# The first norm's modulation taken by channel quarters, as columns applied to a transposed x

### What is the reference?

```python
c_act = jax.nn.silu(c)                                   # (1, 1024)
mod = jnp.einsum('bd,de->be', c_act, w_ada[l]) + b_ada[l]  # w_ada is 1024 x 6144
shift_m, scale_m, gate_m, shift_f, scale_f, gate_f = [m[:, None, :] for m in jnp.split(mod, N_MOD, axis=-1)]
h = (_rms(x) * (1.0 + scale_m) + shift_m).astype(dt)
proj = jnp.einsum('bsd,de->bse', h, w_in[l])             # w_in is 1024 x 4104
# fq, fk, fv, f_og, f_logit, rq, rk, rv, r_gate are column ranges of proj, for two kinds of attention
x = x + gate_m * jnp.einsum('bse,ed->bsd', mixed, w_out[l])
h = (_rms(x) * (1.0 + scale_f) + shift_f).astype(dt)
u = jnp.square(jax.nn.relu(jnp.einsum('bsd,df->bsf', h, w_mlp_in[l])))
x = x + gate_f * jnp.einsum('bsf,fd->bsd', u, w_mlp_out[l])
```

### Which lines change?

The 16 first tiles of w_ada now come as four quarters of 256 channels, shift and scale together, each by two transfers, and all are added up on VectorE, two instructions to a tile. After each quarter TensorE turns the sums into columns (one value for each channel, channels on partitions). x is scaled by its own 1/rms and transposed once, ahead of the modulation; ScalarE then applies scale and shift as the column operands of an activation, quarter by quarter, once for the high part and once for the full value, and VectorE takes the difference. The first three blocks of w_in are done together, quarter by quarter, instead of the first two half by half. Block 2 gets banks of its own; the forget gate, the head norms and the first attention come some tiles later in the order, two kinds of copies (probs_out and cum_rows) go from VectorE to ScalarE, and the three w_ada tiles that followed tiles 8, 9 and 10 of w_in now follow tiles 21, 22 and 23. The diff, cut to its core:

```diff
 
-FIRST = [(0, 0), (0, 1), (1, 0), (1, 1), (0, 2), (0, 3), (1, 2), (1, 3)]
+FIRST_BLOCKS = 3
+FIRST = [(b, q) for q in range(BLK) for b in range(FIRST_BLOCKS)]
...
 
 ADA_ORDER = [1, 0, 2, 4, 3, 5]
 ADA_FIRST = 2 * KC
-ADA_PE = (4, 6, 15)
...
-ADA_AFTER = [8, 9, 10] + list(range(12, 21)) + list(range(24, 36))
+
+
+ADA_AFTER = list(range(12, 36))
...
 def raw_plan():
 
-    seq = [("ada", n) for n in range(KC)] + [("w", s) for s in range(4)] + [("ada", n) for n in range(KC, ADA_FIRST)]
+    seq = []
+    for g in range(BLK):
+        seq += [("ada", n) for n in range(4 * g, 4 * g + 4)]
+        seq += [("w", s) for s in range(FIRST_BLOCKS * g, FIRST_BLOCKS * (g + 1))]
     n = ADA_FIRST
-    for s in range(4, T_END):
+    for s in range(len(FIRST), T_END):
...
         def bank(pb, t):
 
-            return PJ[:, 2 * (pb % 2) + t, :]
+            if pb == 2:
+                return AT[:, 2 + t, :]
+            return PJ[:, 2 * (1 - pb if pb < 2 else pb % 2) + t, :]
...
             def fetch_ada(r):
                 n = RAW_SEQ[r][1]
-                rows = slice(n % KC * P, (n % KC + 1) * P)
                 if n < ADA_FIRST:
-                    fetch(r, dram["w_ada"][0, rows, 0:2 * D].rearrange("p (a b c) -> p a b c", a=2, b=2)[:, :, n // KC, :],
-                          lambda d: d.rearrange("p (a c) -> p a c", a=2))
+                    g, q = divmod(n, 4)
+                    slot_wait(r)
+                    for k in range(2):
+                        src = dram["w_ada"][0, P * (2 * q + k):P * (2 * q + k + 1), 0:2 * D].rearrange(
+                            "p (w g c) -> p w g c", w=2, g=BLK)[:, :, g, :]
+                        dst = raw_slot(r)[:, 512 * k:512 * (k + 1)].rearrange("p (w c) -> p w c", w=2)
+                        sp.dma_start(dst, src).then_inc(raw_full[r % RAW], 16)
                 else:
+                    rows = slice(n % KC * P, (n % KC + 1) * P)
                     col = ADA_ORDER[n // KC] * D
                     fetch(r, dram["w_ada"][0, rows, col:col + D])
 
...
-            for r in range(KC):
+            for t in range(NT):
+                sp.dma_start(x[:, t, :], dram["x"][0, rows_of(t), :]).then_inc(ld_x[t], 16)
+            for r in range(4):
                 fetch_ada(r)
...
-            act.dma_start(bada, dram["b_ada"][:, 0:2 * D]).then_inc(ld_bada, 16)
             act.dma_start(cst[:, 0:C_MIX], dram["const_c"][:, 0:C_MIX]).then_inc(ld_cst, 16)
-            for t in range(NT):
-                act.dma_start(x[:, t, :], dram["x"][0, rows_of(t), :]).then_inc(ld_x, 16)
+            act.wait_ge(acc_zero, 2)
+            for w in range(2):
+                act.dma_start(acc[0:1, 0:2 * D].rearrange("a (g w c) -> a g w c", g=BLK, w=2)[:, :, w, :],
+                              dram["b_ada"][:, w * D:(w + 1) * D].rearrange("a (g c) -> a g c", g=BLK)).then_inc(ld_bada, 16)
 
             act.wait_ge(ld_c, 16)
             nc.scalar.activation(cvec[:, 1, :], cvec[:, 0, :], ACT.Exp, scale=-1.0).then_inc(exp_c, 1)
...
-            act.wait_ge(ld_x, 16 * NT)
             for t in range(NT):
+                act.wait_ge(ld_x[t], 16)
                 nc.scalar.activation(kT[:, t * D:(t + 1) * D], x[:, t, :], ACT.Square,
                                      accum_out=stat[:, S_N1 + t:S_N1 + t + 1]).then_inc(sq_done, 1)
-            act.wait_ge(ld_cst, 16)
+            for t in range(NT):
+                act.wait_ge(rstd_ready, t + 1)
+                nc.scalar.activation(proj[:, t, 0:D], x[:, t, :], ACT.Copy,
+                                     scale=rstd[:, S_N1 + t:S_N1 + t + 1]).then_inc(xn_done, 1)
+            for q in range(4):
+                act.wait_ge(xt_tr, q + 1)
+                nc.scalar.activation(xT[:, 4 * (q % 2):4 * (q % 2) + 4, rows_of(q // 2)],
+                                     PJ[:, q, :].rearrange("p (c s) -> p c s", c=4), ACT.Copy).then_inc(xt_done, 1)
+            act.wait_ge(xt_done, 4)
+
+            def h_quarter(g):
+
+                act.wait_ge(modc_done, g + 1)
+                for k in (2 * g, 2 * g + 1):
+                    c = 2 * g + k
+                    how = dict(scale=modc[:, c + 2:c + 3], bias=modc[:, c:c + 1])
+                    nc.scalar.activation(hT_hi[:, k, :], xT[:, k, :], ACT.Identity, **how).then_inc(h0_hi, 1)
+                    if k >= 4:
+                        act.wait_ge(h0_lo, k - 3)
+                    nc.scalar.activation(pr[:, g % 2, S * (k % 2):S * (k % 2 + 1)], xT[:, k, :], ACT.Identity,
+                                         **how).then_inc(h0_32, 1)
+
+            hi_to(0)
+            h_quarter(0)
+            hi_to(2)
             nc.scalar.activation(identb[:, :], ident, ACT.Copy).then_inc(cast_done, 1)
             nc.scalar.activation(negb[:, :], cst[:, C_NEG:C_NEG + P], ACT.Copy).then_inc(cast_done, 1)
-            hi_to(0)
-            quarter_hi(0, 0)
-            hi_to(2)
-            quarter_hi(0, 1)
-            hi_to(3)
             act.dma_start(wsm[:, :, 0:8], dram["w_in"][0][:, FF_COL:FF_COL + 8].rearrange(
                 "(k p) n -> p k n", p=P)).then_inc(ld_sm, 16)
             act.dma_start(bfor[:, :], dram["b_forget"].broadcast_to([P, 8])).then_inc(ld_sm, 16)
@@ -681,10 +723,10 @@
                           allow_slow_non_contiguous=True).then_inc(ld_sm, 16)
...
             def minus_cum():
 
                 act.wait_ge(cum_mm, 1)
-                act.wait_ge(acc_zero, 3)
+                act.wait_ge(acc_zero, 4)
                 nc.scalar.activation(kT[64:72, :].rearrange("r (h s) -> r h s", h=8),
                                      AT[64:72, 1, 0:S].unsqueeze(1).broadcast_to([8, 8, S]), ACT.Copy,
                                      scale=-1.0).then_inc(cum_done, 1)
...
+            def probs_out(n):
+
+                act.wait_ge(at_tr, n + 1)
+                if n >= 2:
+                    act.wait_ge(at_pv, n - 1)
+                nc.scalar.activation(prT[:, n % 2, :], AT[:, 2, :], ACT.Copy).then_inc(at_trd, 1)
 
             def heads_out(f):
 
@@ -777,15 +834,17 @@
                 gate_ln([bank(b, t) for t in range(NT)], [proj[:, t, col:col + 512] for t in range(NT)])
 
             tiles(T_IN, T_OUT, {
-                4: [ff_turned], 5: [ff_logs, lambda: head_squares(0)], 7: [lambda: head_squares(1), minus_cum],
-                8: [lambda f=f: heads_out(f) for f in range(4)],
-                10: [lambda f=f: heads_out(f) for f in range(4, 8)],
-                11: [lambda: block_out(2, T_IN + 12, FV), lambda: exps(0)],
-                12: [lambda: exps(1)], 13: [lambda: exps(2)], 14: [lambda: exps(3), lambda: fox_squares(0)],
-                15: [lambda: exps(4)], 16: [lambda: exps(5)], 17: [lambda: hi_to(T_IN + 21), lambda: gates_ln(3, OG)],
-                18: [lambda: fox_squares(1)],
-                19: [lambda: gate_sig(0, proj[:, 0, OG:OG + 512]), lambda: gate_sig(1, proj[:, 1, OG:OG + 512])],
-                22: [lambda: turned_out(0), lambda: turned_out(1)], 23: [lambda: mod_row_out(2)],
+                9: [lambda: head_squares(0), ff_turned], 10: [lambda: head_squares(1), ff_logs],
+                11: [lambda: block_out(2, T_IN + 12, FV)], 12: [minus_cum, cum_rows],
+                13: [lambda f=f: heads_out(f) for f in range(4)],
...
+                14: [lambda f=f: heads_out(f) for f in range(4, 8)],
+                15: [lambda: exps(0)], 16: [lambda: probs_out(0), lambda: exps(1)],
+                17: [lambda: probs_out(1), lambda: exps(2), lambda: hi_to(T_IN + 21), lambda: gates_ln(3, OG)],
+                18: [lambda: probs_out(2), lambda: exps(3), lambda: fox_squares(0)],
+                19: [lambda: probs_out(3), lambda: exps(4), lambda: gate_sig(0, proj[:, 0, OG:OG + 512]),
+                     lambda: gate_sig(1, proj[:, 1, OG:OG + 512])],
+                20: [lambda: probs_out(4), lambda: exps(5)], 21: [lambda: probs_out(5)],
+                22: [lambda: turned_out(0), lambda: turned_out(1), lambda: fox_squares(1)], 23: [lambda: mod_row_out(2)],
                 26: [lambda: turned_out(2), lambda: turned_out(3), lambda: quarter_hi(1, 0), lambda: quarter_hi(1, 1)],
                 27: [lambda: block_out(6, T_IN + 28, RV)],
...
                            ALU.subtract).then_inc(raw_done, 1)
                     else:
-                        dve.wait_ge(raw_full[r % RAW], 16 * (r // RAW + 1))
+                        dve.wait_ge(raw_full[r % RAW], raw_full_at(r))
                         if last_ada[0] >= 0:
                             dve.wait_ge(raw_done, last_ada[0] + 1)
                         last_ada[0] = r
-                        if n in ADA_PE:
-                            dve.wait_ge(ada_mm, ADA_PE.index(n) + 1)
...
                         if n < ADA_FIRST:
-                            sums = acc[:, 0:2 * D].rearrange("p (a b c) -> p a b c", a=2, b=2)[:, :, n // KC, :]
-                            tile = raw_slot(r).rearrange("p (a c) -> p a c", a=2)
+                            g, q = divmod(n, 4)
```

(224 more changed lines are left out.)

42 lines of the change are left out of this document (15 added, 27 removed).

### What did one profiled run look like?

The page is one execution under the profiler, slowest core; times in us unless marked ns, Lnnn a source line. Parts: engine busy times, 40 slices in busy tenths (PEclk is TensorE's granted clock), DMA queues, the critical chain, the costliest instruction groups (busy, mean ns, idle before and its releaser), DMA issues.

```text
span 1040.1 us, 14910 instructions
## 1 busy us (share of the span) xinstructions
PE 978.8 (94%) x5630; PEld 825.4 (79%) x5630; DVE 658.2 (63%) x816; ACT 469.3 (45%) x698; POOL 52.9 (5%) x58
## 2 busy tenths in 40 slices
PE   4888999889999999999979999998999989999996
PEld 1567877689999987976679999996786779999995
DVE  4757798885554575455776554557555786565555
ACT  1255555554444544334425444542645725444440
POOL 2021110110000000000020000000000010000000
PEclk9998999999999999899999999999999999999998
DMA  9959867857566476311347465463552357556531
GB/s 288 303 132 299 220 182 245 291 179 269 164 204 198 161 263 156 102 61 61 103 138 253 165 202 200 163 201 120 171 157 98 106 167 250 187 173 200 193 122 41
DMA packets 105625, 186.94 MB, mean 180 GB/s; under 512 B 8433, under 2 KB 58625, under 8 KB 105553
## 3 DMA queue, kind: packets, MB, share of 16 engines
q1 hardware_dynamic: 100160, 176.28, 52.8%
q0 software_dynamic: 2592, 8.53, 3.0%
q10 hardware_dynamic: 2818, 1.40, 0.5%
HBM read 185.13 MB, written 1.05 MB: 179 GB/s over the span
## 4 chain that ended last, share of the span: by engine, by line
PE 77%; DVE 10%; issue 4%; ACT 4%; POOL 2%; DMA 1%; POOLq 0%; DVEq 0%; ACTq 0%
PE PJ L1710 13%; PE PJ L1712 13%; PE PJ L1711 13%; PE AT L1852 8%; PE AT L1851 8%; PE AT L1850 8%; DVE wlo L1029 2%; PE AT L1933 2%; POOL rstd L444 2%; DVE acc L1050 1%; ACT whi L556 1%; PE AT L1701 1%; PE AT L2217 1%; DMA raw<-in_w_out_dram 1%; DVE bn L1111 1%
## 5 line engine op out<-in xcount | busy, mean ns | idle before, releaser
L1850 PE MATMUL AT<-hT_hi,whi 128*128 128x256 f32 x720 | 203.8, 283 | 0.0
L1852 PE MATMUL AT<-hT_hi,wlo 128*128 128x256 f32 x720 | 203.8, 283 | 0.0
L1851 PE MATMUL AT<-hT_lo,whi 128*128 128x256 f32 x720 | 203.7, 283 | 0.0
L1029 DVE TENSOR_TENSOR wlo<-raw,whi 128x1024 fp32r<-128x1024 f32 x144 | 172.5, 1221 | 47.3 <-ACT whi L556 46.4
L1154 DVE TENSOR_TENSOR wlo<-raw,whi 128x1024 fp32r<-128x1024 f32 x144 | 169.8, 1221 | 32.2 <-ACT whi L614 31.5
L556 ACT ACTIVATE whi<-raw 128x1024 fp32r<-128x1024 f32 x144 | 146.3, 1054 | 57.6 <-DMA raw<-in_w_in_dram 37.5
L1710 PE MATMUL PJ<-whi,uhi 128*128 128x512 f32 x432 | 170.2, 394 | 1.5 <-DVE wlo L1029 0.9
L1711 PE MATMUL PJ<-wlo,uhi 128*128 128x512 f32 x432 | 168.6, 390 | 0.0
L1712 PE MATMUL PJ<-whi,ulo 128*128 128x512 f32 x432 | 168.2, 389 | 0.0
L614 ACT ACTIVATE whi<-raw 128x1024 fp32r<-128x1024 f32 x144 | 144.4, 1049 | 47.8 <-PE PJ L1712 43.9
L1710 PE MATMUL PJ<-whi,hT_hi 128*128 128x512 f32 (+1 forms) x336 | 140.5, 418 | 11.3 <-DVE hT_lo L1068 3.9
(11 more groups left out here) (292 smaller groups left out, 1052.2 us busy)
## 6 DMA issues: line engine op xcount, KB each, us to landing
raw<-in_mlp_w_dram SPq DMA_DIRECT2D x128, 512.0 KB, 4.8
raw<-in_w_ada_dram SPq DMA_DIRECT2D x48, 512.0 KB, 6.1
raw<-in_w_in_dram SPq DMA_DIRECT2D x32, 512.0 KB, 6.4
raw<-in_w_mlp_in_dram SPq DMA_DIRECT2D x32, 512.0 KB, 4.9
raw<-in_w_mlp_out_dram SPq DMA_DIRECT2D x32, 512.0 KB, 5.0
raw<-in_c_w_in_dram SPq DMA_DIRECT2D x24, 512.0 KB, 4.5
raw<-in_a_w_in_dram SPq DMA_DIRECT2D x12, 512.0 KB, 4.7
raw<-in_w_out_dram SPq DMA_DIRECT2D x8, 512.0 KB, 5.6
```

Of the source, the lines that this page charges most:

```text
L1029: tt(wlo[:, n % SPL, :], raw_slot(r), whi[:, n % SPL, :].bitcast(F32), ALU.subtract).then_inc(raw_done, 1)
L1850: mm(o, whi[:, s % SPL, c], hT_hi[:, k, :], start=first, stop=False, skip_group_check=True)
L1851: mm(o, whi[:, s % SPL, c], hT_lo[:, k, :], start=False, stop=False, skip_group_check=True)
L1852: ins = mm(o, wlo[:, s % SPL, c], hT_hi[:, k, :], start=False, stop=last, skip_group_check=True)
```

### How fast was the old version?

| quantity | before |
|---|---|
| median of 3 runs | 1045.06 us (1044.67 to 1045.13) |
| the profiled execution: its own time | 1041.88 us |
| the profiled execution: its span | 1040.1 us |
| TensorE matmul busy | 978.8 us, 94% of the span |
| VectorE busy | 658.2 us, 63% |
| ScalarE busy | 469.3 us, 45% |
| GpSimd busy | 52.9 us, 5% |
| mean granted clock of TensorE | 0.98 of full speed |
| chain that ended last | TensorE 77%, VectorE 10%, issue 4%, ScalarE 4%, GpSimd 2%, DMA 1% |

### What did the forecast say?

No single engine was taken to bound the kernel where the change acts. Tile twelve 26 us earlier, less about 7 us moved and new head-norm waits, additions and copies about cancelling, kept 11 us: 1034 us, range 1026 to 1042 us.

### What happened to the run time?

Run time stayed within half a per cent, down by 0.27%.

The changed kernel took 1041.58 us (median of 20 runs, 1038.29 to 1043.96) against 1043.78 us (median of 20 runs) for the kernel before, timed beside it. The ratio is 0.9973 with a 95% interval of 0.9962 to 0.9985: faster, by 2.2 us between the medians and 2.8 us by the ratio, and not by the 11 us forecast. The profiled execution has a span of 1039.9 us and a time of its own of 1041.78 us.

A forecast was written before the change was run, and what follows sets the result against it.

The forecast's parts named there:

- First matmul at 18 us, a quarter every 13 us: Start of the projections: first matmul at 18 us instead of 27.5 us, then each quarter about 13 us of VectorE work.
- Tile twelve done at 65 us, a lead of 26 us: Projections: last quarter starts at 57 us, twelfth tile ends near 65 us instead of 90.8 us, 26 us earlier.
- About 7 us of matmuls only moved: After tile twelve: head transposes and forget-gate matmuls, about 7 us, are not saved but come later.
- With new waits in the head norms I keep 11 us: Whole kernel: of the 26 us lead, after moved work and new head-norm waits, 11 us remain, giving 1034 us.
- the additions and the copies were to cancel: Later projection stage: 3.8 us of additions moved onto busy VectorE; copies given to ScalarE return about as much.
- VectorE's rate as the limit, the strongest way to a slower time: Tile twelve to out projection: VectorE (2.5 of 2.73 us per tile, plus attention) limits, 1049 us; slower overall 0.10.
- Transfers were taken as slack: Each quarter: 3.7 MB of transfers, 9.4 us, set beside about 13 us of VectorE work.
- the 3.8 us put down for them: Later stage, VectorE already busy 9.73 of 10 us: the moved additions of w_ada add 3.8 us there.

### Why the prediction had the direction and not the size

**Main cause.** (Tiles of w_in are counted from 0, so the twelfth is tile 11; the ring is the six raw slots that all weights come through; the cumulation is TensorE's running sum of the forget gate's logarithms.) The changed kernel leads by 20.4 us when the twelfth tile of the projection is done (70.4 us instead of 90.8 us), but part of this lead is work and waits put off: the kernel before had by then already done the cumulation, both head norms and the head transposes, and TensorE had waited 6.1 us among them. In the changed kernel these come in the next 25 us, as 6.6 us of matmuls and 7.2 us of idle TensorE, and 6.6 us of the lead are left at the first scores. Most of the idle time, 5.6 us, comes from the in-order VectorE: held by the two head norms and their square roots on GpSimd, it neither frees slots of the raw ring nor finishes the forget gate. That this hold is what keeps the gain small is shown by taking it away. With nothing changed but that each head norm is cut in two, so that VectorE works on the ring while the roots are taken, the ratio to the kernel before went from 0.9973 (0.9962 to 0.9985) to 0.9926 (0.9899 to 0.9953). With GpSimd's tables fetched later as well it was 0.9907 (0.9875 to 0.9939), 1035.2 us, where the later tables alone, timed beside it, gave 0.9969 (0.9948 to 0.9990), 1042.1 us.

The marks of one execution are known to some 3 us only: the changed kernel's first scores came at 95.1 us, and at 98.1 us in an execution of a kernel that is the same up to there (the copies of probabilities back on VectorE). Still, with whole head norms and the rest of the order ahead of the scores unchanged they came at 95.1, 95.2, 98.1 and 98.2 us in four executions, and with cut ones at 91.6 and 93.6 us.

**First matmul at 18 us, a quarter every 13 us.** Nearly right: 19.7 us, and 13.2 us a quarter. VectorE sets the pace there, as forecast: eight half additions take 6.47 us, three low parts 3.7 us, and TensorE stands at the low parts of h in each quarter.

**Tile twelve done at 65 us, a lead of 26 us.** Missed, by 5.4 us in the time and 5.6 us in the lead: 70.4 us and 20.4 us. The start took 1.7 us, the periods 0.7 us, and the last quarter 2.8 us, as it lasts 11.0 us (59.36 to 70.36 us) instead of the 8.2 us of its tiles, because the forget gate's 16 matmuls (62.3 to 64.3 us) and four small ones stand in it. The forecast had counted these among the work that only comes later, behind the mark.

**About 7 us of matmuls only moved.** Close in size. From 70.4 to 95.1 us TensorE was busy 17.46 us, of which four tiles are 10.9 us; the other 6.6 us are the cumulation and the head transposes, with what the half clock adds to them. What it left out is that waits move with this work: 6.1 us of them stood in the kernel before ahead of the same mark.

**"With new waits in the head norms I keep 11 us."** This sum is the step that failed. It was a lead of 26 us, less 7 us of moved matmuls, less some 8 us for waits that no row stood for; the additions and the copies were to cancel. Measured, it was 20.4 us, less 6.6 us, less 10.5 us, which leaves 3.3 us at the first MLP matmul. So two terms were mis-sized: the lead at tile twelve by 5.6 us and the waits by 2.5 us. From 70.4 to 95.1 us TensorE stood idle 7.2 us, 5.6 us of it at the cumulation. VectorE began the head norm of block 1 at 71.2 us and was out of it at 76.1 us; the input of the gate's last step was there at 73.0 us, the step ran at 78.7 us, behind the norm, an addition of w_ada and a low part. In the attention behind it the changed kernel lost another 5.4 us against before: 3.5 us idle (3.3 us of it in two waits for a softmax), 1.9 us of busy time, in which the clock was at half for 3.4 us. So 20.4 - 6.6 - 7.2 - 5.4 = 1.2 us were left when the attention was done. By the first MLP matmul it was 3.3 us, since VectorE stood further ahead there: the low part of tile 25 was done at 133.9 us, with TensorE at the end of the attention at 135.1 us, where before it was done at 141.0 us, with TensorE there at 136.25 us. The 10.5 us are thus 7.2 + 5.4 - 2.1.

**The wait that TensorE shows was not alone.** With the gate's last step put ahead of the norm, the 5.6 us went and nothing was gained (0.9968, 0.9954 to 0.9981): the norm then ended later, tile 17 was asked for at 81.4 us and landed at 89.8 us, and ScalarE, transposes and scores stood behind it; TensorE waited 6.6 us at the head transposes instead of 1.6 us. Both chains begin in the norm that holds VectorE, and of the edits tried only the one that frees VectorE brought the scores forward.

The Trainium skill, "DVE: scalar operands, raw-bit mode, write accounting and state across instructions", section "Flops that outlive an instruction", states that "The DVE's queue is one in-order queue". This trace agrees: the gate's last step stood 5.6 us, with its input ready, behind a norm, an addition and a low part that it does not depend on.

**VectorE's rate as the limit, the strongest way to a slower time.** It did not come. VectorE was busy 9.55 of 10 us between 140 and 150 us (9.73 us before), but with cut norms and late tables scores that came 3.5 us earlier gave an MLP 3.3 us earlier. That the three additions moved behind tiles 21 to 23 cost the 3.8 us put down for them is not shown: moved to where VectorE was idle the kernel got slower (1.0012, 0.9987 to 1.0038), and their transfers had pushed weights back in the ring (tile 16 landed at 87.9 us instead of 75.6 us). Nor was a price of the copies of probabilities on ScalarE shown: with them back on VectorE it took 119.9 us from first scores to MLP, with them on ScalarE 119.8 us.

**Transfers were taken as slack.** In the quarters that held, but not at the seam. The sum compared 9.4 us of transfers with 13 us of VectorE and went no further; a ring that is freed by the busiest engine passes each of its holds on to the DMA engines, which moved 127 GB/s from 75 to 80 us and 399 GB/s from 85 to 90 us, catching up. GpSimd's 1.3 MB of tables fell into the same time; fetched later, tile 17 landed in 5.2 us instead of 8.0 us. The Trainium skill, "DMA: Bandwidth & Descriptors", section "Issuing engines are not separate DMA queues", states that transfers of all issuing engines run on the same 16 DMA engines and interleave; these two landings agree. The later tables alone moved no score: 98.22 us, beside 98.10 us in an execution with the tables in their old place and the same half-clock stretches.

**What is left open.** The 5.4 us in the attention: moving the gate work and the rotation turned one wait into another (1.0008, 0.9988 to 1.0027), and moving the copies of probabilities did nothing; which of the shared banks and orders sets it was not settled. The other copies given to ScalarE, the rows of the cumulation (1.88 us at 82.3 us, ahead of the head copies), were not put back; TensorE waited 1.2 us for the head copies behind them. Cutting the norms frees ring slots and brings the gate's last step forward at once; the second alone won nothing, the first alone was not tried. The cut norms with late tables measured 0.9907 and without them 0.9926, with intervals that overlap, so the tables' own share is not shown.

In the two profiled executions the lead of 3.3 us at the MLP is gone at the end (spans 1040.1 and 1039.9 us), though the program is the same from there. Windows from 420 to 460 us, of the kernel before and of the changed one:

```profile
420.00:460.00 40.00, 40.00 (x294) 34.49 (x292) 17.47 (x39) 13.93 (x38) 0.00 (x0) 0.83 0.25 79
```

```profile
420.00:460.00 40.00, 40.00 (x254) 33.88 (x253) 17.11 (x38) 12.75 (x36) 0.00 (x0) 0.74 0.19 65
```

The mean granted clock was 0.83 and 0.74 of full speed over 40 us: 0.09 x 40 = 3.6 us more for the changed one, which is the whole lead. The length of such stretches differs between executions (0.70 to 0.84 over the same 40 us in the ten profiled executions of these kernels, whose program is the same there), so the timed runs are what tells the gain.

They also hint at a part of the lead that goes to the clock. The mean granted clock was 0.9768 of full speed over the 20 runs of the changed kernel, against 0.9795 (35 runs) and 0.9772 (25 runs) for the kernel before in the two groups of experiments. Within one group it was 0.9762 for the changed kernel with the gate's last step moved forward against 0.9795, and 0.9749 and 0.9758 with late tables and with the copies back against 0.9772. Differences of 0.0014 to 0.0033 are, as an estimate, 1.5 to 3.4 us in 1040 us. No run isolates this.

### What carries over to other kernels?

When a change brings a start forward, follow the lead past the seam. Take it at a mark at which both kernels have the same work behind them, here 6.6 us and not 20.4 us. List what each in-order engine does in the first 25 us behind it, and give every wait inside a step (here a root on another engine) a row of its own. Where one engine frees the slots that transfers need, cut its multi-engine steps so that it works on the ring while the other engine answers; here that moved the ratio by 0.0047, the change itself by 0.0027. A single long wait of TensorE is to be taken away only after asking what stands behind it.

### What did the runs show of the hardware?

A packet of 1 KB took 46 ns of its DMA engine and one of 2 KB took 84 ns (medians of the trace's packet records), so the quarters' rows of 256 columns cost 92 ns for what rows of 512 columns cost 84 ns. The half-clock stretches moved from execution to execution: in the first 90 us of the changed kernel they lay at 17 to 24, 44 to 51 and 79 to 82 us. In an execution of the kernel with the copies of probabilities back on VectorE they lay at 56 to 63 and 80 to 87 us (and its matmuls of 512 columns took 0.63 us instead of 0.39 us from 20.8 to 25.7 us too); there the first scores came 3 us later, 98.1 instead of 95.1 us, though the program is the same up to them.
